# Expert slots placed in a spread order, and the expert items software-pipelined on TensorE

### What does this kernel compute?

```python
# D_MODEL = 2048, SEQ = 512, N_EXPERTS = 32, TOP_K = 2, D_EXPERT = 512, all float32
def hierarchical_moe(h, ...):          # after adaLN, attention, retention, output projection
    ...                                # top-1 group, top-2 experts: eid, gate per token
    # the 1024 (token, expert) pairs are sorted by expert and padded to blocks
    def expert_block(args):
        x_i, e = args
        return (jax.nn.silu(x_i @ w1[e]) * (x_i @ w3[e])) @ w2[e]
    yb = lax.map(expert_block, (xb, block_e))
    y = zeros.at[slot_tok].add(yb * slot_w[:, None])
    return y
# x = x + g2 * y
```

### What does the change do?

Slot rank r of an item is no longer put in row r. A table `rank_of` gives each of the 64 rows a rank: ranks 0 to 15 are one to each block of four adjacent rows, then ranks 16 to 31 likewise, and so on. Gather, products and scatter use the rows as the table has them. On TensorE the first pair of pieces of item i+1 (its "head": a quarter of gate and up) is multiplied between the transposes of item i's result and item i's down product; the loads are issued in that order (head of i, w2 of i-1, rest of i), with a semaphore for each kind of piece in place of one for all.

```diff
+    block, lane = np.divmod(np.arange(SLOTS), 4)
+    rank_of = np.broadcast_to(((lane - block // 4) % 4 * 16 + block).astype(np.float32), (P, SLOTS))
...
-            chain(dve.tensor_tensor(slot_hot[:, :, :], iota_n, per[:, 3, :]..., ALU.is_equal))
+            chain(dve.tensor_tensor(slot_hot[:, :, :], rank_of[:, :].unsqueeze(1)..., per[:, 3, :]..., ALU.is_equal))
...
+            load_head(1, 1)
+            load_body(1, 1)
+            with sp.Fori(2, NE) as i:
+                load_head(i, i)          # pieces 0, 1: held on head_used
+                load_w2(i - 1, i - 1)    # pieces 8 to 11: held on w2_used
+                load_body(i, i)          # pieces 2 to 7: held on body_used
...
-            with pe.Fori(0, items) as i:
-                pe.wait_ge(xT_out, 2 * i + 2)
-                pe.wait_ge(uv_out, i + 1)
-                for c in range(0, UV_PIECES, 2):
...
+            def begin_item(i):
+                pe.wait_ge(xT_out, 2 * i + 2)
+                up_gate(i, 0, head_used)
...
+            pe.sem_inc(w2_used, 2 * FT)
+            begin_item(0)
+            with pe.Fori(0, items - 1) as i:
+                for c in range(HEAD_PIECES, UV_PIECES, 2):
+                    up_gate(i, c, body_used)
+                hold(pe, xg_in, 16 * i + 32)
+                transpose_rows()
+                turn_uv(i)
+                begin_item(i + 1)
+                down(i)
+            for c in range(HEAD_PIECES, UV_PIECES, 2):
+                up_gate(items - 1, c, body_used)
+            hold(pe, xg_in, 16 * items + 16)
+            transpose_rows()
+            turn_uv(items - 1)
+            down(items - 1)
```

More of the change, by code:

```diff
@@ L76 @@
 UV_PIECES = 8
+HEAD_PIECES = 2
 NOWHERE = 8191
@@ L106, in constants @@
         "iota": np.ascontiguousarray(iota),
+        "rank_of": np.ascontiguousarray(rank_of),
         "entry": entry.reshape(P, 2, 2 * TT).astype(np.float32),
@@ L223, in hybrid_block @@
         gates = at("gates", [P, TT, 2], F32, 66272)
-        extra_e = at("extra_e", [1, MAX_ITEMS - NE], I32, 66304)
-        n_items = at("n_items", [1, 1], I32, 66368)
+        late_e = at("late_e", [1, MAX_ITEMS - NE + 1], I32, 66304)
+        n_items = at("n_items", [1, 1], I32, 66400)
         xg = at("xg", [SLOTS, D], F32, 67584)
@@ L238, in hybrid_block @@
         entry = at("entry", [P, 2, 2 * TT], F32, C0 + 1952)
+        rank_of = at("rank_of", [P, SLOTS], F32, C0 + 2048)
         route_w = at("route_w", [P, KT, NG + NE], F32, 57920)
@@ L399, in hybrid_block @@
         m_in = [sem(f"m_in{i}") for i in range(ITEM_PIECES)]
-        m_used = sem("m_used")
+        head_used = sem("head_used")
+        body_used = sem("body_used")
+        w2_used = sem("w2_used")
         idx_ready = sem("idx_ready")
@@ L421, in hybrid_block @@
         ATTN_CONSTS = 3
-        ROUTE_CONSTS = 10
+        ROUTE_CONSTS = 11
         def extra_pieces(c):
@@ L505, in load_piece, with load_body, load_head, load_w2 @@
                 sp.dma_start(m_raw[c][:, :], src).then_inc(m_in[c], 16)
-            def load_item(i, e):
-                for c in range(ITEM_PIECES):
-                    hold(sp, m_used, ITEM_PIECES * (i - 1) + c + 1)
+            def load_body(i, e):
+                for c in range(HEAD_PIECES, UV_PIECES):
+                    hold(sp, body_used, (UV_PIECES - HEAD_PIECES) * (i - 1) + c - HEAD_PIECES + 1)
+                    load_piece(c, e)
+            def load_head(i, e):
+                for c in range(HEAD_PIECES):
+                    hold(sp, head_used, HEAD_PIECES * (i - 1) + c + 1)
+                    load_piece(c, e)
+            def load_w2(i, e):
+                for c in range(UV_PIECES, ITEM_PIECES):
+                    hold(sp, w2_used, FT * (i + 1) + c - UV_PIECES + 1)
                     load_piece(c, e)
@@ L524, in _ @@
                 load_piece(c, 0)
-            with sp.Fori(1, NE) as i:
-                load_item(i, i)
+            load_head(1, 1)
[4 more added lines that the diff above has]
+                load_body(i, i)
             sp.wait_ge(items_ready, 2)
@@ L530, in _ @@
                 with sp.Fori(NE, items) as i:
-                    e = sp.value_load(extra_e[0:1, bass.ds(i - NE, 1)], min_val=0, max_val=NE - 1)
-                    load_item(i, e)
+                    e = sp.value_load(late_e[0:1, bass.ds(i - NE + 1, 1)], min_val=0, max_val=NE - 1)
+                    load_head(i, e)
+                    e_before = sp.value_load(late_e[0:1, bass.ds(i - NE, 1)], min_val=0, max_val=NE - 1)
+                    load_w2(i - 1, e_before)
+                    load_body(i, e)
             with sp.Else():
                 sp.nop()
+            e_last = sp.value_load(late_e[0:1, bass.ds(items - NE, 1)], min_val=0, max_val=NE - 1)
+            for c in range(UV_PIECES, ITEM_PIECES):
+                hold(sp, w2_used, FT * items + c - UV_PIECES + 1)
+                load_piece(c, e_last)
             hold(sp, xgT_done, items + 1)
@@ L538, in _ @@
             sp.dma_start(g2_row[:, :], mod_flat[3 * D:4 * D].partition_broadcast(P)).then_inc(g2_in, 16)
-            hold(sp, m_used, ITEM_PIECES * items)
+            hold(sp, w2_used, FT * items + 2 * FT)
             hold(sp, y_scattered, 16 * items)
@@ L645, in _ @@
             pool.dma_start(route_b[:, NG:], A["b_fine"].rearrange("l g e -> l (g e)").to_broadcast([P, NE])).then_inc(route_in, 16)
-            for table_of, name in ((strict[:, :], "strict"), (iota[:, :], "iota"), (entry[:, :, :], "entry")):
+            for table_of, name in ((strict[:, :], "strict"), (iota[:, :], "iota"), (entry[:, :, :], "entry"), (rank_of[:, :], "rank_of")):
                 pool.dma_start(table_of, A[name]).then_inc(route_in, 16)
@@ L906, in _ @@
             items = act.value_load(n_items[0:1, 0:1], min_val=NE, max_val=MAX_ITEMS)
-            act.sem_inc(uv_out, 1)
             take_x(0)
             with act.Fori(0, items) as i:
-                act.wait_ge(m_used, ITEM_PIECES * i + UV_PIECES)
+                act.wait_ge(body_used, (UV_PIECES - HEAD_PIECES) * (i + 1))
                 act.activation(uv_sb[:, :], psum[:, 4, :], ACT.Copy).then_inc(uv_out, 1)
@@ L919, in _ @@
                 act.activation(sig[:, :, :], uT, ACT.Exp, scale=-1.0).then_inc(sig_exp, 1)
-                act.wait_ge(m_used, ITEM_PIECES * i + ITEM_PIECES)
+                act.wait_ge(w2_used, FT * (i + 3))
                 act.wait_ge(y_free, i + 1)
@@ L1273, in _ @@
             iota_n = iota[:, :].unsqueeze(1).broadcast_to([P, 2 * TT, SLOTS])
-            chain(dve.tensor_tensor(slot_hot[:, :, :], iota_n, per[:, 3, :].unsqueeze(2).broadcast_to([P, 2 * TT, SLOTS]), ALU.is_equal))
+            chain(dve.tensor_tensor(slot_hot[:, :, :], rank_of[:, :].unsqueeze(1).broadcast_to([P, 2 * TT, SLOTS]), per[:, 3, :].unsqueeze(2).broadcast_to([P, 2 * TT, SLOTS]), ALU.is_equal))
             chain(dve.tensor_tensor(column_hot[:, :, :], iota_n[:, :, 0:TABLE],
@@ L1284, in _ @@
             chain(dve.tensor_reduce(extra_f[:, :], which_o[:, :, :], AX.X, ALU.add))
-            dve.tensor_scalar(extra_e[:, :], extra_f[:, :], float(NE - 1), None, ALU.min).then_inc(items_ready, 1)
+            chain(dve.memset(late_e[:, 0:1], NE - 1))
+            dve.tensor_scalar(late_e[:, 1:], extra_f[:, :], float(NE - 1), None, ALU.min).then_inc(items_ready, 1)
             dve.wait_ge(entries_placed, 1)
@@ L1311, in _ @@
                 dve.tensor_tensor(aT[:, :, :], sig[:, :, :], uvT[:, :, 1, :], ALU.mult).then_inc(a_ready, 1)
-                dve.wait_ge(m_used, ITEM_PIECES * i + ITEM_PIECES)
+                dve.wait_ge(w2_used, FT * (i + 3))
                 dve.wait_ge(y_free, i + 1)
@@ L1606, in _, with up_gate, turn_uv @@
             transpose_rows()
-            with pe.Fori(0, items) as i:
+            def up_gate(i, c, used):
+                pe.wait_ge(m_in[c], 16 * i + 16)
+                pe.wait_ge(m_in[c + 1], 16 * i + 16)
+                for j in range(4):
+                    k = 4 * (c // 2) + j
+                    cols = slice(DE * j, DE * (j + 1))
+                    mu = mm(psum[0:SLOTS, 4, :], xT[:, k, :], m_raw[c][:, cols], start=k == 0, stop=k == KT - 1)
+                    mv = mm(psum[SLOTS:P, 4, :], xT[:, k, :], m_raw[c + 1][:, cols], start=k == 0, stop=k == KT - 1)
+                mu.then_inc(used, 1)
+                mv.then_inc(used, 1)
+            def begin_item(i):
                 pe.wait_ge(xT_out, 2 * i + 2)
+                up_gate(i, 0, head_used)
+            def turn_uv(i):
                 pe.wait_ge(uv_out, i + 1)
-                for c in range(0, UV_PIECES, 2):
[L1613 to L1626, removed]
                 for f in range(FT):
@@ L1629, in _, with down @@
                 m.then_inc(uvT_done, 1)
+            def down(i):
                 pe.wait_ge(a_ready, i + 1)
@@ L1639, in _ @@
                                start=f == 0, stop=f == FT - 1)
-                    m.then_inc(m_used, 1)
+                    m.then_inc(w2_used, 1)
```

(2 more changed lines are left out.)

### Where does the old version spend its time?

The page is one execution under the profiler, slowest core; times in us unless marked ns, Lnnn a source line. Parts: engine busy times, 40 slices in busy tenths (PEclk is TensorE's granted clock), DMA queues, the critical chain, the costliest instruction groups (busy, mean ns, idle before and its releaser), DMA issues.

```text
span 2312.2 us, 25726 instructions
## 1 busy us (share of the span) xinstructions
PE 1856.0 (80%) x8535; PEld 1123.3 (49%) x8535; DVE 858.8 (37%) x1021; ACT 413.3 (18%) x626; POOL 149.6 (6%) x231
## 2 busy tenths in 40 slices
PE   1379989989998999899768877777777877777781
PEld 1258768768786878678643322222222222222220
DVE  6976646645555455433541111111111111111115
ACT  2132332332213221522101000000000000000001
POOL 2000000000000000200000000000000000000000
PEclk8589999999998999899879999999899899989896
DMA  8945445536445444643439999999999999999976
GB/s 335 376 147 182 146 144 178 186 116 221 146 146 187 162 154 159 255 120 124 175 140 418 410 414 409 401 414 402 396 400 411 400 402 398 407 387 395 399 322 240
DMA packets 138711, 648.89 MB, mean 281 GB/s; under 512 B 15808, under 2 KB 15928, under 8 KB 83872
## 3 DMA queue, kind: packets, MB, share of 16 engines
q1 hardware_dynamic: 128384, 608.22, 68.3%
q0 software_dynamic: 10272, 39.97, 5.0%
HBM read 637.08 MB, written 29.92 MB: 288 GB/s over the span
## 4 chain that ended last, share of the span: by engine, by line
PE 48%; DMA 37%; DVE 9%; issue 3%; ACT 1%; POOL 1%; SPq 1%; DVEq 0%; ACTq 0%; POOLq 0%
DMA m_raw<-in_w 34%; PE psum L1372 11%; PE psum L1374 10%; PE psum L1373 10%; PE psum L1618 7%; PE psum L1637 2%; DVE ada_acc L962 2%; DMA ada_raw<-in_w_ada 1%; PE psum L1463 1%; PE psum L1403 1%; PE psum L1512 1%; PE psum L1500 1%; DVE h L1206 1%; PE psum L1384 1%; DMA head_rows<-in_ret_norm_w 1%
## 5 line engine op out<-in xcount | busy, mean ns | idle before, releaser
L1618 PE MATMUL psum<-m_raw,xT 128*64 128x512 f32 x1056 | 482.7, 605 | 111.8 <-DMA m_raw<-in_w 110.3
L1372 PE MATMUL psum<-w_hi,act_hi 128*128 128x512 f32 x1152 | 462.5, 401 | 35.2 <-DVE w_lo L1008 25.8
L1619 PE MATMUL psum<-m_raw,xT 128*64 128x512 f32 x1056 | 485.0, 607 | 0.0
L1374 PE MATMUL psum<-w_hi,act_lo 128*128 128x512 f32 x1152 | 452.2, 393 | 0.0
L1373 PE MATMUL psum<-w_lo,act_hi 128*128 128x512 f32 x1152 | 451.5, 392 | 0.0
L1637 PE MATMUL psum<-m_raw,aT 128*64 128x512 f32 x528 | 303.1, 739 | 115.4 <-DVE aT L1311 115.4
L1618 PEld LDWEIGHTS psum<-m_raw,xT 128*64 128x64 f32 x1056 | 140.2, 139 | 428.3 <-issue 428.0
L1638 PE MATMUL psum<-m_raw,aT 128*64 128x512 f32 x528 | 303.0, 739 | 0.0
L1008 DVE TENSOR_TENSOR w_lo<-w_raw,w_hi 128x1024 fp32r<-128x1024 f32 x144 | 176.2, 1223 | 270.0 <-ACT w_hi L752 267.0
L1372 PEld LDWEIGHTS psum<-w_hi,act_hi 128*128 128x128 f32 x1152 | 218.4, 190 | 85.9 <-issue 31.8
L1297 DVE COPY xT<-psum 128x512 f32<-128x512 f32 x34 | 23.5, 691 | 598.1 <-PE psum L1598 598.1
(11 more groups left out here) (264 smaller groups left out, 1307.6 us busy)
## 6 DMA issues: line engine op xcount, KB each, us to landing
m_raw<-in_w SPq DMA_DIRECT2D x396, 1024.0 KB, 25.2
ada_raw<-in_w_ada SPq DMA_DIRECT2D x128, 512.0 KB, 3.5
w_raw<-in_w_in SPq DMA_DIRECT2D x112, 512.0 KB, 4.6
ada_raw<-in_w_ada SPq DMA_DIRECT2D x32, 1024.0 KB, 7.6
w_raw<-in_w_out SPq DMA_DIRECT2D x32, 512.0 KB, 3.9
y_in<-y_dram SPq DMA_DIRECT2D x8, 1024.0 KB, 13.3
x_st<-in_x POOLq DMA_DIRECT2D x4, 1024.0 KB, 8.7
x<-in_x POOLq DMA_DIRECT2D x4, 1024.0 KB, 9.7
```

The costliest lines, as they stand in the source:

```text
L1372: mm(psum[:, t, :], act_hi[:, k, tok], wh, start=k == 0, stop=False)
L1374: m = mm(psum[:, t, :], act_lo[:, k, tok], wh, start=False, stop=k == KT - 1)
L1618: mu = mm(psum[0:SLOTS, 4, :], xT[:, k, :], m_raw[c][:, cols], start=k == 0, stop=k == KT - 1)
L1619: mv = mm(psum[SLOTS:P, 4, :], xT[:, k, :], m_raw[c + 1][:, cols], start=k == 0, stop=k == KT - 1)
```

### What were the times without the change?

| what | before |
|---|---|
| median of three runs | 2311.8 us |
| profiled execution, its own time / its span | 2313.83 us / 2312.2 us |
| PE busy | 1856.0 us (80%) |
| DVE / ACT / POOL busy | 858.8 / 413.3 / 149.6 us |
| chain that ended last | PE 48%, DMA 37% (`m_raw<-in_w` alone 34%), DVE 9% |
| weight pieces `m_raw<-in_w` | x396, 1024.0 KB each, 25.2 us to landing |
| DMA queue q1 (weights, plain loads) | 608.22 MB, 68.3% of 16 engines' span |
| DMA queue q0 (among it gathers and scatters) | 39.97 MB, 5.0% |

### What did the forecast say?

The prediction took the weight stream, not TensorE, to bound the expert items: 2311.8 less 30 (even engine load), 12 (shorter end) and 6 (less lag) gives about 2264 us, range 2250 to 2292.

### Did it help?

Run time went down by 0.56%.

The changed kernel took 2299.18 us (median of four runs, 2295.63 to 2303.4) against 2312.58 us before (four runs, 2310.12 to 2313.77): a ratio of 0.9944, 95% interval 0.9923 to 0.9965, some 13 us less. The forecast was 2264 us, with a range of 2250 to 2292. The profiled execution took 2303.4 us, its span 2301.4 us.

A forecast was written before the change was run, and what follows sets the result against it.

The forecast's parts named there:

- the 36 that were expected of it: Row order: 30 us saved over 29 expert items, plus perhaps 6 us from less lag of straggling engines at the end.
- The weight stream bounds the items: Expert items: paced by the weight stream, not TensorE, which took 27.4 us an item with full buffers against 32.9 later.
- The loss of rate is unequal load of the engines: Expert items: first DMA engines carry 104 rows against mean 99.9; spreading cuts 32.9 us to about 31.9, saving 30 us.
- the picture of four adjacent rows to an engine: Gather and scatter: if an engine serves four adjacent rows, the first engines carry 96+8=104 rows an item.
- The end gets 12 us shorter by the pipelining: Last item: w2 pieces arrive last, silu runs under their flight, TensorE finishes some 2 us behind the last byte; 12 us saved.
- The straggling engines' lag shrinks, perhaps 6 us more: End of the expert items: slow DMA engines lag less behind the others, saving perhaps 6 us.
- If the rows are dealt otherwise only the end is gained, 2298 us: Expert items: if rows already go evenly to engines, only the end is gained, about 2298 us; no chance given.
- The transfer queue could run dry: New load order: queue empty 1 us or so per item, 32 us lost against 12 gained, 2332 us; slower given 0.04.

### Why was the prediction wrong?

**The main cause of what was measured.** All of the gain, 13 us, is the row order's. With the row order changed alone the kernel took 2300.2 us against 2313.6; with the pipelining alone 2312.9, a ratio of 0.9998 (0.9988 to 1.0007). The row order evens out the work of the 16 DMA engines that carry the weight stream: before, the first and the last engine's part of a weight piece drifted apart by about 1.3 us in each item, up to 20 us; after, by about 0.35 us. It came to 13 us, and not to the 36 that were expected of it, because most of the bandwidth that the stream misses is lost otherwise: in each item's gather, which writes into 64 of the 128 partitions and slows most packets in flight. With gathers that moved almost nothing the kernel took 2240.2 us, 59 us less than the changed one, of which, by an estimate from 31 rows an item at 313 ns on 16 engines, some 20 are the gathered bytes themselves and some 39 the slowing; the rate was 421 or 422 GB/s over each 200 us.

**"The weight stream bounds the items": right.** TensorE's busy time between 1900 and 2100 us fell from 153.3 to 149.4 us of 200 and its granted clock rose from 0.91 to 0.96, and the item still took 32.45 us against 32.93. With the pipelining alone the clock rose as well, to 0.97, and the time stayed.

**"The loss of rate is unequal load of the engines": the step that failed.** The prediction took the whole difference between 413 and 397 GB/s for engines that wait for a slower one, and so 30 us. The window of the kernel before that it rested on, 1900 to 2100 us, said otherwise: its DMA share was 1.01, where 1 is all 16 engines busy. Waiting engines lower the share; here the share stood at 1 while the rate fell, which means packets that take longer. Counted from the records of packets of 512 bytes and more between 1300 and 2150 us, on average 0.073 of 16 engines had no packet before and 0.020 after. That is 0.46 and 0.13%, not 4%. The falls of the rate belong to the gathers: 1.27 us lost in each before, 1.29 us after, so the row order does not touch them; 33 times 1.3 is 43 us. Unequal load there was, as the share of 0.20 at 2245 us rightly told, but less of it: the drift of 1.3 us in each item is about half of the 2.5 us that eight rows of 311 ns would make, so the picture of four adjacent rows to an engine for both gather and scatter is not confirmed.

**"The end gets 12 us shorter by the pipelining": failed.** The prediction saw 14 us of work between the last transposes and the last result and took most of its weight pieces for landed. They had not: before, the last piece of gate and up landed at 2246.0 and the four of the down product at 2248.5 to 2255.9, so silu already ran under their flight. The new order keeps this, with landings at 2236.9 and at 2239.3 to 2246.8, and the way from the last gate and up piece to the last copy is 19.6 us before and 18.0 after. TensorE was to finish some 2 us behind the last byte; the last copy began 8.1 us behind it after and 9.7 before; after, the down product, begun at 2246.1, takes 8.8 us by itself. Pipelining between items can shorten nothing behind the last item, whose own chain of gate and up, silu and down is the same.

**"The straggling engines' lag shrinks, perhaps 6 us more": right.** Of the last gate and up piece, the last engine's part landed 18.4 us behind the first before and 12.9 after, 5.5 us less. The piece as a whole landed 9.1 us earlier in the profiled execution. Measured from the moment at which the table of the items' row numbers was ready (1188.8 before, 1195.2 after), so without the part that the change does not touch, it is 15.5 us earlier; with the row order alone 16.0, with the pipelining alone 1.5. The lag makes 5.5 of these 15.5 us. In the other 10 the first engine's part lands earlier too: this is what there was of the 30 us.

**"If the rows are dealt otherwise only the end is gained, 2298 us"** hit the number, 2299.2 measured, by luck: the end gave nothing, the evened load gave it all. **"The transfer queue could run dry"** did not happen.

**Why the rate falls in a gather.** With a plain transfer of 64 fixed rows into the same 64 partitions in the gather's place it fell as well (399 GB/s over 200 us, 2340.3 us); with the same bytes in 128 partitions it did not (421 GB/s, 2278.4 us). So it is neither the indirection nor the second queue, but goes with the number of partitions written. The packets were halved along with that, to 4 KB; 8 KB packets into 128 partitions on the same queue, at the start of the changed kernel, left the rate at 420 GB/s, which speaks against their size. The Trainium skill, in "SBUF — State Buffer", section "Door 1: The DMA port swizzle (why `[64,N]` ≈ `[32,N]`)", says that partitions 0 to 63 are reached through only eight of the 16 DMA ports of the memory, the same eight as partitions 0 to 31. The trace agrees: 421 GB/s with 128 partitions, down to 229 in a microsecond with 64. By that rule no order of the slots within 64 rows can help, as together they still reach only those eight ports; this agrees with 1.27 and 1.29 us. Which port each packet used is in no record here, so that the ports are the cause is not shown; nor is it settled why most weight packets in flight slow down (85% of them in the changed kernel took over 400 ns), and not only half. The scatters, which read 64 partitions, cost no rate; why writing alone is sensitive was not tried.

**Open.** The part ahead of the expert items, whose code but for one more small constant is the same in all, ended between 1186.5 and 1197.0 us in the seven profiled executions, for reasons not found. That is why the profiled executions of before and after differ by 17 us behind that point and by 11 us in all. What spreads the engines by the remaining 0.35 us in each item was not settled either: of the 12.9 us at the last item 7.7 were left with gathers that moved almost nothing, and 8.0 with the plain transfer of 64 rows into 64 partitions. A kernel with right results that gathers into 128 partitions was not run, so what the layout gives there is not known; the kernel with the transfer into 128 partitions worked on wrong rows.

### What carries over to other kernels?

When a stream of full-width loads is the bound, read DMA share and rate together: a lower share is idle engines (uneven or late work), a full share at a lower rate is packets that take longer, and evening out the load cures only the first. The share is too coarse for a slow drift between the engines (1.01 before and after here); the gap between the first and the last part of a piece shows it. A small side transfer into 64 partitions can cost the stream far more than its bytes: here 0.5 MB in each of 33 items cost about 62 us more in all in 64 partitions than in 128, so a layout over all 128 is worth trying. The software pipeline on an engine that already waited for the stream gained nothing, and before counting on a shorter end, look up when the last pieces land.

### What did the hardware show that was not expected?

- 8 KB packets took 309 to 324 ns (median 313) where no gather was in flight, 421 GB/s for all 16 engines; during one mostly 450 to 650 ns, for weight packets and gathered rows alike, though only the gather was confined to 64 partitions.
- The loss grows with the rows: over the 28 gathers after, a line through the points gives 0.28 us and 29 ns for each row (7 to 64 rows, correlation 0.95). The plain transfer of 64 rows lost 1.9 us each time, the same bytes in 128 partitions 0.06.
- Engines that share one stream drift apart slowly: 1.3 us in each item added up to 20 us over some 15 items, and there the lead stopped growing.
